# Layer 0's head in a gated-branch encoder: modulation computed as columns, and x modulated as it leaves PSUM

## What was changed

- The 2048 columns of `ada_w` are loaded as four bf16 pieces of 512 columns by GpSimd's queue (pieces 2 and 0, then weight "a", then 3 and 1, then "ga"). The products are made with the weight as the stationary side, so that the modulation comes out as columns, in two halves (slices k 0 to 3 and 4 to 7).
- Tiles of x are transposed by blocks, two slices k to a bank, and modulated as they are evicted, by ScalarE, in block 0 by VectorE too. Projection a of block 0 is made in two halves in the head.
- The squares of later tiles go to items 1 to 8, their rsqrt is made on GpSimd (add and power); transposes go to items 0, 6, 8 and 10. Later x tiles and small loads are issued behind "ga".
- The four items of block 4 alternate with those of block 3, in both layers, and the small output row has two buffers.

```diff
-    w(0, "a", 0 * K8, K8, ("adaw", 4))
+    w(0, "a", 0 * K8, K8)
...
-        adach = [r([128, 2048], F32) for _ in range(4)]
+        adab = [r([128, 8, 512], BF16) for _ in range(4)]
...
+        X_SQ = {1: (8,), 2: (9,), 3: (10,), 4: (11,), 5: (16, 12), 6: (13,), 7: (14,), 8: (15,)}
+        X_T = {0: 1, 6: 2, 8: 4, 10: 3}
+        X_MOD = {0: (1, 0, 2), 1: (1, 2, 4), 2: (1, 4, 6), 3: (1, 6, 8), 6: (2, 0, 4), 7: (2, 4, 8), 8: (4, 0, 8),
+                 10: (3, 0, 4), 11: (3, 4, 8)}
...
-        AORD = (0, 1, 2, 4, 3)
+        AITEMS = [(bi, g) for bi in range(3) for g in range(4)] + [(bi, g) for g in range(4) for bi in (4, 3)]
...
-        def pe_x0(pe, t):
...
+        def pe_x0(pe, bi, pair, of):
+            c0, Wd, tl = BLOCKS[bi]
+            R = TILES[tl[-1]][1]
+            b = fill(pe, of, ("tp", 0, bi, pair), ("P0.hm", bi, 2 * pair + 1))
+            pv = pbf(b).rearrange("p (k t) -> p k t", t=512)
+            for j, t in enumerate(tl):
+                pe.wait_ge(*at("P0.xn", 0, t))
+                for kk in range(2):
+                    k = 2 * pair + kk
+                    ins = pe.transpose(out=pv[:, kk, j * 128:j * 128 + R], in_=xnb0[xslot(t)][0:R, k * 128:(k + 1) * 128],
+                                       identity=ident_b[0:R, 0:R])
+            ins.then_inc(*ev("pe_P0", "P0.full", 0, bi, pair))
+        def pe_adah(pe, cg):
+            pe.wait_ge(*at("adah", cg))
+            for j in range(4 * cg, 4 * cg + 4):
+                jj = j - 4 * cg
+                ins = mm8(pe, banks[7][:, 2 * j:2 * j + 2], lambda k: adab[cg][:, k, jj * 128:(jj + 1) * 128],
+                          lambda k: scT[:, k, :])
+            ins.then_inc(*ev("pe_ada", "adah.full", cg))
+        def pe_A0_half(pe, ks):
+            wa = W[0, "a"]
+            for g in range(4):
+                for k in ks:
+                    ins = pe.matmul(banks[bank("A.a", 0, g)][:, :], lhsT=wa[:, k, g * 128:(g + 1) * 128],
+                                    rhs=hT[:, k, 0:512], start=(k == 0), stop=(k == 7))
+                if ks[-1] == 7:
+                    ins.then_inc(*ev("pe_A", "A.full.a", 0, g))
 
         def pe_head(pe):
 
             pe.wait_ge(*at("identb"))
+            for pair in range(4):
+                pe_x0(pe, 0, pair, "head")
             pe.wait_ge(*at("scT"))
-            for t in range(4):
-                pe_x0(pe, t)
-            ab = [fill(pe, "main", ("ada", 0, cg), ("ada.row", cg)) for cg in range(4)]
-            for c in range(8):
-                pe.wait_ge(*at("adaw", c))
-                for cg in range(4):
-                    ins = pe.matmul(banks[ab[cg]][0:2, :], lhsT=scTf[:, c, :], rhs=adach[c % 4][:, cg * 512:(cg + 1) * 512],
-                                    start=(c == 0), stop=(c == 7))
-                    if c == 7:
-                        ins.then_inc(*ev("pe_ada", "ada.full", 0, cg))
-                if c < 7:
-                    ins.then_inc(*ev("pe_ada", "ada.mm", c))
-                if c < 4:
-                    pe_x0(pe, 4 + c)
-            pe.wait_ge(*at("ada.row", 1))
-            pe.wait_ge(*at("ada.row", 3))
-            b = fill(pe, "main", ("cols",), ("modc", 0, 0))
-            for j in range(16):
-                ins = pe.transpose(out=banks[b][:, 2 * j:2 * j + 2], in_=modr[0:2, j * 128:(j + 1) * 128],
-                                   identity=ident_f[0:2, 0:2])
-            ins.then_inc(*ev("pe_ada", "cols.full"))
+            pe_adah(pe, 2)
+            pe_adah(pe, 0)
+            pe.wait_ge(*at("w", 0, "a"))
+            pe.wait_ge(*at("P0.hm", 0, 1))
+            pe.wait_ge(*at("P0.hm", 0, 3))
+            for g in range(4):
+                fill(pe, "head", ("A.a", 0, g), ("A.copied", 0, g))
+            pe_A0_half(pe, (0, 1, 2, 3))
+            pe.wait_ge(*at("modh", 0))
+            pe_adah(pe, 3)
+            pe_adah(pe, 1)
+            pe.wait_ge(*at("P0.hm", 0, 5))
+            pe.wait_ge(*at("P0.hm", 0, 7))
+            pe_A0_half(pe, (4, 5, 6, 7))
+            emptied[7] = ("modh", 1)
+            turn["main"] = 3
 
         def pe_late(pe, it):
 
-            for t in {5: (8, 9, 10, 11), 8: (16, 12, 13, 14), 9: (15,)}.get(it, ()):
-                pe_x0(pe, t)
+            if it in X_T:
+                for pair in range(4):
+                    pe_x0(pe, X_T[it], pair, "main")
...
+                    if l == 0:
+                        pe_late(pe, it)
+                        if g == 0 and it > 0:
+                            pe.wait_ge(*at("P0.hm", bi, 7))
+                    else:
+                        if it == 0:
+                            pe.wait_ge(*at("w", l, "a"))
+                        if g == 0:
+                            pe.wait_ge(*at("P0.hT", l, tl[-1]))
+                    if l == 1 or it >= 4:
+                        b = fill(pe, "main", ("A.a", l, it), ("A.copied", l, it))
+                        mm8(pe, banks[b][:, 0:Wd], lambda k: wa[:, k, gs], lambda k: hT[:, k, c0:c0 + Wd]).then_inc(
+                            *ev("pe_A", "A.full.a", l, it))
...
+        def act_x0_mod(act, bi, ks):
+            c0, Wd, tl = BLOCKS[bi]
+            sq = 1 if bi == 4 else 0
+            for k in ks:
+                if k % 2 == 0:
+                    act.wait_ge(*at("P0.full", 0, bi, k // 2))
+                    act.wait_ge(*at("modh", k // 4))
+                act.activation(out=hT[:, k, c0:c0 + Wd], in_=x0_out(bi, k), func=AF.Identity,
+                               scale=modcs[0][:, 8 + k, sq:sq + 1], bias=modcs[0][:, k, sq:sq + 1]).then_inc(
+                    *ev("act_P0", "P0.hm", bi, k))
 
         def act_head(act):
-            for _, s, t in steps(8, (3, 1, 0)):
-                if s == 0:
+            for h in range(2):
+                for t in range(4 * h, 4 * h + 4):
                     act_x0_sq(act, t)
...
+                act_x0_rstd(act, 4 * h, 4 * h + 4)
+            act_x0_mod(act, 0, (0, 1))
+            act_x0_mod(act, 0, (4, 5))
...
+                    if l == 0 and it == 0:
+                        for i in range(4):
+                            act_A_copy(act, 0, i)
+                    if l == 0 and it in X_MOD:
+                        act_x0_mod(act, X_MOD[it][0], range(*X_MOD[it][1:]))
+                    if l == 1 or it >= 4:
+                        act_A_copy(act, l, it)
...
+                        for t in X_SQ.get(it, ()):
+                            act_x0_sq(act, t)
...
-        def dve_x0_mod(dve, bi):
-            c0, Wd, tl = BLOCKS[bi]
-            sq = 1 if bi == 4 else 0
-            for t in tl:
-                dve.wait_ge(*at("P0.raw", 0, t))
-            for k in range(8):
-                dve.tensor_scalar(out=hT[:, k, c0:c0 + Wd], in0=hT[:, k, c0:c0 + Wd], scalar1=modcs[0][:, 8 + k, sq:sq + 1],
-                                  scalar2=modcs[0][:, k, sq:sq + 1], op0=ALU.mult, op1=ALU.add).then_inc(
-                    *ev("dve_P0", "P0.hT", 0, tl[-1]))
+        def dve_x0_mod(dve, ks):
+            for k in ks:
+                if k % 2 == 0:
+                    dve.wait_ge(*at("P0.full", 0, 0, k // 2))
+                    dve.wait_ge(*at("modh", k // 4))
+                dve.tensor_scalar(out=hT[:, k, 0:512], in0=x0_out(0, k), scalar1=modcs[0][:, 8 + k, 0:1],
+                                  scalar2=modcs[0][:, k, 0:1], op0=ALU.mult, op1=ALU.add).then_inc(
+                    *ev("dve_P0", "P0.hm", 0, k))
+        def dve_adah(dve, h):
+            mc, ad = modcs[0], adcs[0]
+            dve.wait_ge(*at("adah.full", h + 2))
+            dve.wait_ge(*at("adah.full", h))
+            for cg in (h + 2, h):
+                j0 = 4 * cg
+                ins = dve.tensor_tensor(out=mc[:, j0:j0 + 4, :], in0=banks[7][:, 2 * j0:2 * j0 + 8].rearrange("p (j s) -> p j s", s=2),
+                                        in1=ad[:, j0:j0 + 4].unsqueeze(2).broadcast_to([128, 4, 2]), op=ALU.add)
+                if cg >= 2:
+                    ins.then_inc(*ev("dve_ada", "modh.add", h))
+                    dve.wait_ge(*at("modh.add", h))
+                    dve.scalar_tensor_tensor(out=mc[:, j0:j0 + 4, :], in0=mc[:, j0:j0 + 4, :], scalar=1.0,
+                                             in1=ad[:, 16 + j0:20 + j0].unsqueeze(2).broadcast_to([128, 4, 2]), op0=ALU.add,
+                                             op1=ALU.mult).then_inc(*ev("dve_ada", "modh.s", h))
+                else:
+                    ins.then_inc(*ev("dve_ada", "modh", h))
 
         def dve_head(dve):
-            for t in range(8):
+            for t in range(4):
                 dve_x0_xn(dve, t)
-            for cg in (2, 3):
-                dve.wait_ge(*at("ada.full", 0, cg))
-                dve.tensor_copy(out=modr[:, cg * 512:(cg + 1) * 512], in_=banks[bank("ada", 0, cg)][0:2, :]).then_inc(
-                    *ev("dve_ada", "ada.row", cg))
-            dve.wait_ge(*at("cols.full"))
             dve.wait_ge(*at("adc"))
-            mc, ad = modcs[0], adcs[0]
```

(100 more changed lines are left out.)

65 lines of the change are left out of this document (13 added, 52 removed).

## The computation

```python
for l in range(2):                      # DEPTH
    shift, scale, gate = split(silu(c) @ ada_w[l] + ada_b[l])
    h = rmsnorm(x, pre_g[l]) * (1 + scale) + shift        # x: (T, 1024)
    z = h @ w_in[l]                     # columns: a, g_a, u, v_b, g_b, q, k, v_c, g_c, z_lr, g_m
    y_a = pool_mixer(a, hist) * silu(g_a)   # 4 groups of 128 channels, trailing means of 2/4/8/16 rows
    y_b = sgu_mixer(u, v_b) * silu(g_b)
    y_c = rmsnorm(gla(q, k, v_c, z_lr)) * silu(g_c)
    m = sigmoid(g_m0) * (y_a @ w_oa) + sigmoid(g_m1) * (y_b @ w_ob) + sigmoid(g_m2) * (y_c @ w_oc)
    x = x + gate * rmsnorm(m @ w_out, post_g[l])
```

## The kernel as it stood

| | |
|---|---|
| median of 3 runs | 1630.46 us (1629.84 to 1632.56) |
| profiled execution, its own time | 1628.25 us |
| its span on the slowest core, core 5 | 1626.7 us |
| spans of the 8 cores | 1618.3 to 1626.7 us |
| TensorE busy | 1517.3 us, 93% |
| VectorE, ScalarE, GpSimd busy | 54%, 39%, 21% |
| DMA queue q0 (issued by GpSimd, with cast to bf16) | 57.51 MB as written |
| DMA queue q1 | 70.81 MB |

### Profiler output for the unedited kernel

How to read it: one execution, slowest core, us unless ns; L and a number is a source line. 1 busy time by engine, 2 the same in 40 slices (tenths; PEclk the granted TensorE clock), 3 DMA queues, 4 the chain that set the end, 5 groups by cost and what they waited for, 6 DMA issues and landing times.

```text
span 1626.7 us, 27903 instructions; the slowest of 8 cores (1618.3 to 1626.7 us)
## 1 busy us (share of the span) xinstructions
PE 1517.3 (93%) x8674; PEld 735.2 (45%) x8674; DVE 876.8 (54%) x1632; ACT 642.4 (39%) x1492; POOL 346.8 (21%) x410
## 2 busy tenths in 40 slices
PE   4788999999899999999877998999999999999997
PEld 1244444555444444444433444445544444444443
DVE  1276575677534343434678756667764344443455
ACT  5173614666431222222556353366653222222244
POOL 0010012555210101000443010255541000100036
PEclk9888999999999999999999999999999999999999
DMA  8944414222918376252975023322277005323057
GB/s 256 219 77 62 60 26 59 46 40 51 153 17 107 42 102 73 44 79 27 228 220 111 2 33 55 41 46 46 50 116 96 1 3 63 39 28 52 1 187 240
DMA packets 157711, 130.11 MB, mean 80 GB/s; under 512 B 63572, under 2 KB 145060, under 8 KB 156544
## 3 DMA queue, kind: packets, MB, share of 16 engines
q0 software_dynamic: 81424, 57.51, 26.8%
q1 hardware_dynamic: 76144, 70.81, 15.9%
HBM read 152.92 MB, written 19.78 MB: 106 GB/s over the span
## 4 chain that ended last, share of the span: by engine, by line
PE 77%; DVE 8%; ACT 5%; issue 4%; DMA 4%; SPq 1%; DVEq 0%; POOL 0%; ACTq 0%; POOLq 0%
PE bank L353 72%; DMA arena<-w_in 2%; DMA arena<-ada_w 1%; DVE arena L1208 1%; PE bank L623 1%; PE bank L625 1%; PE bank L631 1%; DVE arena L1389 1%; DVE arena L1401 1%; DVE arena L1422 1%; DVE arena L1373 1%; ACT arena L819 1%; DVE arena L1286 1%; DVE arena L1139 0%; DVE arena L1409 0%
## 5 line engine op out<-in xcount | busy, mean ns | idle before, releaser
L353 PE MATMUL bank<-arena 128*128 128x512 bf16 (+2 forms) x7456 | 1393.5, 346 | 12.1 <-DVE arena L1040 4.9
L353 PEld LDWEIGHTS bank<-arena 128*128 128x128 bf16 (+1 forms) x7456 | 634.9, 99 | 716.2 <-issue 45.0
L1355 DVE TENSOR_TENSOR arena<-bank,arena 128x512 f32<-128x512 f32 (+1 forms) x240 | 142.8, 598 | 319.8 <-PE bank L353 313.7
L936 ACT ACTIVATE arena<-bank 128x512 f32<-128x512 f32 (+1 forms) x240 | 125.2, 522 | 445.6 <-DVE arena L1362 216.1
L1594 POOL TENSOR_TENSOR arena<-arena 128x1024 f32<-128x1024 f32 (+1 forms) x34 | 85.7, 2521 | 154.9 <-DVE arena L1373 88.3
L1531 POOL TENSOR_SCALAR arena<-arena 128x256 bf16<-128x256 f32 x120 | 108.6, 921 | 38.0 <-DVE arena L1317 37.9
L1258 DVE TENSOR_TENSOR arena<-arena,bank 128x512 bf16<-128x512 bf16 (+1 forms) x80 | 46.1, 593 | 66.8 <-ACT bank L847 66.8
L1462 POOL DMA_DIRECT2D arena<-w_oa x8 | 6.1, 765 | 326.9 <-PE bank L353 319.4
L847 ACT ACTIVATE bank<-bank 128x512 f32<-128x512 f32 (+1 forms) x80 | 39.5, 508 | 72.3 <-PE bank L353 72.3
L1401 DVE SCALAR_TENSOR_TENSOR arena<-bank,arena 128x512 f32<-128x512 f32 (+1 forms) x68 | 47.9, 745 | 34.3 <-ACT arena L983 34.3
L1477 POOL DMA_DIRECT2D arena<-w_in x22 | 19.9, 910 | 211.3 <-PE bank L353 113.1
(11 more groups left out here) (147 smaller groups left out, 1161.2 us busy)
## 6 DMA issues: line engine op xcount, KB each, us to landing
arena<-w_in POOLq DMA_DIRECT2D x22, 1024.0 KB, 15.4
arena<-xin SPq DMA_DIRECT2D x32, 512.0 KB, 11.0
arena<-w_in POOLq DMA_DIRECT2D x24, 512.0 KB, 16.1
arena<-ada_w SPq DMA_DIRECT2D x8, 1024.0 KB, 14.0
arena<-ada_w POOLq DMA_DIRECT2D x8, 1024.0 KB, 16.0
x1s<-arena SPq DMA_DIRECT2D x16, 512.0 KB, 5.0
arena<-x1s SPq DMA_DIRECT2D x16, 512.0 KB, 6.2
y<-arena SPq DMA_DIRECT2D x16, 512.0 KB, 3.7
```

The lines of the kernel that those rows point to most:

```text
L353: ins = pe.matmul(out, lhsT=lhs(k), rhs=rhs(k), start=(k == 0), stop=(k == n - 1))
L936: act.activation(out=gsg[i][:, 0:Wd], in_=banks[bank("M.g", l, dm, bi, i)][:, 0:Wd], func=AF.Sigmoid).then_inc(*ev("act_M", "M.sig", l, dm ...
L1355: dve.tensor_tensor(out=t_, in0=p, in1=gsg[i][:, 0:Wd], op=ALU.mult).then_inc(*ev("dve_M", "M.mul", l, dm, bi, i))
```

## On the chip

The edit saved 1.2% of the run time.

The kernel after the change takes 1609.32 us (median, 1608.6 to 1610.48), the kernel before 1630.15 us in the same comparison: 20.8 us less, a ratio of 0.9878 with a 95% interval of 0.9866 to 0.989. What an experiment costs is its time less 1609.32 us; the kernel before read 1630.15, 1630.55 and 1630.7 us beside them (medians of undisturbed executions), so the bases agree within 0.6 us.

The account below looks back on a forecast made before the run. The prediction took the head and layer 0's pool mixer to be bound by loads, then by TensorE with gaps. Its terms, 8 + 6 + 10 - 2 + 1 = 23 us, gave 1608 us, range 1598 to 1623.

Parts of the forecast that it names:

- The loads: Head: 16.8 MB of source at 300 GB/s from 6 us lands at 62 us; second projection starts at 65 us, 8 us gained.
- the strongest way to the other side: Head: GpSimd's cast loads in 2 KB pieces bring modulation weights and "ga" 25 us late; about 1634 us, slower given 0.04.
- The start of the mixer: Layer 0, kernel before: mixer starts only at 73.2 us, when its weights have landed; moved to 65 us, 8 us gained.
- The projections done ahead: Head: block 0's four "a" projections, some 7 us, are done before the second projection starts; 6 us gained.
- The head as a whole: Head, layer 0: 8 us from the earlier start and 6 us from block 0's "a" projections made before it.
- The spread sums: Layer 0's mixer: with GpSimd rsqrt and sample items between large ones, regain 8 of 10 us TensorE idle from 100 to 160 us.
- The mixer: Layer 0, 100 to 160 us: 8 us of TensorE idle time and some 2 us by clock regained, 2 us charged for ScalarE.
- 2 us for ScalarE: Layer 0's mixer, items 6 and 7: evictions and a sum make some 4.4 us against TensorE's 3.7; 2 us charged.
- The alternation: Layer 1's mixer A: sample items set between large ones gain 1 us; in layer 0 counted within the 8 us of idle time.
- The sum: Whole kernel: 8 + 6 + 10 - 2 + 1 = 23 us gained, reaching the end because TensorE is nearly full afterwards.

## Review

### Why the prediction was right, and what it had wrong

**The main cause.** The kernel is 20.8 us faster (1630.15 to 1609.32 us) for two reasons of about equal size. Of the 19.4 us by which the median core's span is shorter, 8.8 us are there by the time mixer A is through with block 0 (at the own matmul of its fourth item, 91.0 and 82.3 us), and 8.1 us more by its last own matmul in layer 0. In the head, block 0 is worked on while the last weight, "ga" of projection g, is still being loaded, and no other load is ahead of that weight. With 32 a projections alone moved behind the weight "ga", 9.5 us were lost (1618.8 us); with the products of two pieces and four evictions moved with them, 16.5 us (1625.8 us). With the later x tiles and small loads put ahead of the weights, the first item's own matmul came 18.6 us later and the kernel took 1629.7 us. With the new load order alone put into the kernel before, it took 1622.0 instead of 1630.7 us, while the median core's span fell by 5.5 us. In the mixer, sums and transposes of later tiles no longer leave TensorE without work for long, and the clock stays up: with the sums bunched and the rsqrt back on ScalarE the kernel took 1616.5 us, 7.1 us more, and with the four sample items together again 1616.3 us, 6.9 us more.

**The loads.** The prediction reckoned 16.8 MB at 300 GB/s from 6 us and put "ga" at 62 us and the first projection g at 65 us. The trace has "ga" landed at 61.3 to 62.2 us in the three cores read, and g at 65.3 us (core 5, and the median of all). That step held, and with it the view that 2 KB pieces with a cast would not be slower; the strongest way to the other side, modulation weights 25 us late, didn't come. On core 5 g came some 8 us earlier, as summed, by the median core 7.0 us (72.3 to 65.3).

**The start of the mixer.** The prediction took 73.2 us for the start of the mixer in the kernel before and counted all four a projections done ahead as new. The trace has the first a projection of that kernel at 67.4 us on core 5, already ahead of "ga"; what waited until 73.2 us was projection g. So three of the four were new, worth 5.2 us of TensorE at full clock (24 matmuls of 0.216 us). On the other hand the 24 matmuls behind that wait took 8.0 us on core 5, at a mean granted clock of 0.64, and 6.5 to 7.9 us on the others: 1.3 to 2.8 us of low clock that no term had.

**The projections done ahead.** They were priced at 6 of 7 us. With them moved behind "ga" the kernel lost 9.5 us: the 32 matmuls took 8.3 us there (core 3), and all items that followed moved with them and gave nothing back. The mechanism was right, the size short.

**The head as a whole.** The sum had 14 us (8 and 6). By the own matmuls of block 0's items 13.0 us are gained at the second and 8.8 us at the fourth. In between lies a gap that no term had: on core 5 TensorE idles 3.4 of the 4 us from 72 to 76 us and then runs 4 us at a granted clock of 0.50. VectorE stood in it with item 2's running sum behind the row scaling of a later tile, which waited 3.3 us for GpSimd's power and, behind that, ScalarE's square. The spread sums, which were counted as a gain only, made that gap: with the sums bunched the fourth own matmul came 3.3 us earlier, and the clock of core 5 stayed at 1.00 from 64 to 84 us.

**The mixer.** The prediction read 50.3 of 60 us busy at a clock of 0.84 to 0.92 (the third stretch was at 0.83) and hoped for 8 us of idle time and 2 us by the clock, less 2 us for ScalarE, 8 net. Behind block 0 8.1 us were gained, so the net size came out. The split failed: by the median core idle time fell by 3.8 us (12.8 to 9.0) and TensorE's busy time for the same matmuls by 3.4 us (57.5 to 54.1), which is clock. The gaps were cut short rather than removed, and long ones had cost twice, once idle and once in matmuls at 1.2 GHz. With the sums bunched TensorE idled from before 100 to 106 us on core 3, then had 5 us at a clock of 0.52. That the net fits is in part luck: too much hoped for from idle time, too little from the clock.

**ScalarE.** A modulated eviction was priced from a raw one, 1.0 us per 1024 columns, so 0.5 us per 512. It takes 0.78 us per 512 columns (mean of 24 in the mixer, core 5), 1.1 us more in each item with four of them than was reckoned. The Trainium skill, "ScalarE: Activation LUTs", section "What ACT_TABLE_LOAD costs", gives 186 ns and 0.833 ns a column, and 93 ns for each pointer operand: an estimate of 799 ns here, by its figures, and the trace agrees. What these 1.1 us cost the kernel wasn't tried.

**The alternation.** The prediction gave it 1 us in layer 1 and left its share in layer 0 within the 8. With the old order of items in both layers the kernel took 1616.3 us, 6.9 us more: 3.3 us by the end of layer 0's A (1.1 of them there before any sample item) and some 2 us within layer 1's A. Its worth was undersized, for the same reason: four sample items in a row left TensorE idle 2.9 of 5 us and put the next 5 us at a clock of 0.50.

**The sum.** It was 23 us and the time 1608 us; measured are 20.8 us and 1609.3 us. The head came out 5 us smaller than summed, the mixer as summed but by another way, layer 1's A at 1.2 us (1 summed), and some 1.3 us came where nothing was reckoned, most of it between layer 0's A and mixer C. So the time is closer than the steps were. The single costs, 9.5 for the projections, 7.1 for the sums and 6.9 for the alternation, add up to 23.5 us without the load order, more than the 20.8 us that all bring together: they share gaps and clock drops, or the rest of the change costs something. Which of the two wasn't tried, nor were the column products or the evictions with modulation put back by themselves.

### What to carry to other kernels

In a head where the DMA engines are full, sort the loads by first use and keep everything else off all queues until the last needed one has landed: some 4.6 MB on another queue cost 18.6 us here. Then order the work so that what needs only the early loads, in halves of a contraction if need be, is done before the last one: it was worth more than its own time at full clock here, as the stages behind it are chained. When side work is spread over many items, look at what it stands ahead of in each engine's order: here it cost 3.3 us in the items that came first and had no need of it, and gained 10.5 us in the rest. Judge a gap of TensorE by the granted clock of the stretch behind it as well, and put short items between long ones.

### What the runs showed of the hardware

- On core 5 the clock drops added more than half of their gaps' price again. In the kernel before, five stretches of 4 us from 100 to 148 us were at 0.55 to 0.64; worked out from that core's rows of 4 us, an estimate, their matmuls took 6.8 us longer than at full clock, beside 9.9 us idle in and right ahead of them. After the change, with at most 1.2 us idle in each 4 us, none from 84 to 148 us was below 1.00 on that core. Core 5 is the clearest: between block 0's end and the last own matmul its mean clock was 0.88 before, that of the others 0.90 to 0.93.
- Loads with a cast, 2 KB of f32 a row piece, kept up the rate of 300 GB/s that the prediction had estimated: x, modulation and the two weights, 16.8 MB of source of which 12.6 MB are cast, had landed 61 to 62 us into the span on the three cores read, some 300 GB/s counted from 6 us.
- GpSimd's power of a [128, 1] column takes 588 ns (mean of 8, one of them of two columns), so that with the add ahead of it (225 ns) a reciprocal root costs 0.8 us, a tile at a time, on an engine that was busy 22% of the span. On ScalarE it took 1.8 us for four tiles at once, 1.28 us of which is the table load, and a second load of 1.28 us for the next Silu.
